# Reordering the first layer of a transformer kernel: heads in one list, first input groups on x before its token scale

### Which function is being tuned?

```python
hn = rms_norm(x, norm_mix_g[l])            # x * rsqrt(mean(x*x) + eps) * gain
u = hn @ w_in[l]
u_mla, u_fox, u_ssm, u_gate = jnp.split(u, split_at, axis=-1)
y_a = mla_branch(...) @ w_br_mla[l]        # low-rank q, kv; norms, up-projections, rope; 8 heads
y_b = fox_branch(...) @ w_br_fox[l]        # 8 heads with a forget gate from u_fox
y_c = ssm_branch(...) @ w_br_ssm[l]        # convolution, 16 state-space heads, norm
g = jax.nn.sigmoid(u_gate + b_gate[l]).reshape(Bsz, S, N_BRANCH, D_MODEL)
merged = g[:, :, 0] * y_a + g[:, :, 1] * y_b + g[:, :, 2] * y_c
x = x + merged @ w_out[l]
x = x + conv_ffn(rms_norm(x, norm_ffn_g[l]), ...)
...                                        # two more layers; both also read keys and values of mem
```

### Which lines change?

Four things, all in the first layer.

1. The first groups, `min` and `min2`, take x with its gain but without the token scale (`xrh`, `xrl`); the scale is multiplied in when VectorE empties the bank. The scaled x is split again (`again`) for `fqk` and what follows. The 24 columns of `fdt` move into the zero columns of `min2`.
2. The constants that are needed first land alone; x and the first load of `min` land in alternating quarters, are split by quarters, and `min` 0 is multiplied quarter by quarter. Twelve matmuls on constants come before.
3. The norm of mem, `trig` (in four pieces, the sine as a step of its own) and the up-projections stand between the groups of `fqk`, `fv` and `memkv`; `uq`, `uk` and `uv` come in runs of two to four groups.
4. The heads of `fox`, `mla` and `ssd` form one list of 32; beside a transposition `xt` or a `cb`, a dense group is made in two halves.

```diff
+EARLY = P + 3
...
-    st = norm("x1") + [("g", "fdt", 0)]
-    st += [("g", "min", 0), ("ft",)] + norm("mem") + [("g", "min", 1), ("g", "min2", 0)]
-    st += [("g", "memkv", 0), ("trig",)] + [("g", "memkv", n) for n in range(1, 4)]
-    st += [("sq", "cq"), ("g", "fqk", 0), ("nm", "cq"), ("sq", "ckv"), ("g", "fqk", 1), ("nm", "ckv")]
-    st += [("sq", "f0"), ("g", "fqk", 2), ("nm", "f0"), ("sq", "f1"), ("g", "fqk", 3), ("nm", "f1")]
-    st += [("sq", "f2"), ("g", "fv", 0), ("nm", "f2"), ("sq", "f3"), ("g", "fv", 1), ("nm", "f3")]
-
-    up = [("g", "uq", n) for n in range(4)] + [("g", "uk", n) for n in range(4)]
-    up += [("g", "uv", 0), ("g", "uv", 1)]
-    for t, g in enumerate(up):
-        st += [g] + ([("sq", f"m{t}")] if t < 8 else []) + ([("nm", f"m{t - 1}")] if 1 <= t <= 8 else [])
-        st += [("rope", t - 2)] if t >= 2 else []
+    st = [("raw", 0), ("head", 0), ("raw", 1), ("head", 1), ("sq", "x1", 0), ("raw", 2), ("head", 2), ("sq", "x1", 1)]
+    st += [("raw", 3), ("head", 3), ("sq", "x1", 2), ("sq", "x1", 3), ("first",), ("ns", "x1", 0), ("nm", "x1")]
+    st += [("again", 0), ("again", 1), ("g", "min", 0), ("again", 2), ("again", 3), ("g", "min", 1), ("g", "min2", 0)]
+    st += [("rest",), ("sq", "cq"), ("g", "fqk", 0), ("nm", "cq"), ("sq", "ckv"), ("kr",), ("g", "fqk", 1), ("nm", "ckv")]
+    st += [("trig", 0), ("sq", "f0"), ("g", "fqk", 2), ("nm", "f0"), ("trig", 1)] + [("sq", "mem", i) for i in range(4)]
+    st += [("g", "uq", 0), ("g", "uq", 1), ("sq", "f1"), ("sq", "m0"), ("g", "fqk", 3), ("ns", "mem", 0), ("ns", "mem", 3), ("nm", "mem")]
+    st += [("nm", "f1"), ("ft",), ("trig", 2), ("trig", 3), ("sin",)]
+
+    st += [("g", "uq", 2), ("nm", "m0"), ("sq", "f2"), ("sq", "m1"), ("g", "uq", 3), ("g", "fv", 0), ("nm", "f2")]
+    st += [("rope", 0), ("nm", "m1"), ("sq", "f3"), ("sq", "m2"), ("g", "fv", 1), ("nm", "f3")]
+    st += [("rope", 1), ("nm", "m2"), ("sq", "m3"), ("g", "memkv", 0), ("rope", 2)]
+    st += [("g", "uk", 0), ("nm", "m3"), ("g", "uk", 1), ("sq", "m4"), ("g", "uk", 2), ("g", "uk", 3), ("rope", 3)]
+    st += [("nm", "m4"), ("sq", "m5"), ("g", "uv", 0), ("g", "uv", 1)]
+    for t in range(5, 8):
+        st += [("g", "memkv", t - 4), ("rope", t - 1), ("nm", f"m{t}")] + ([("sq", f"m{t + 1}")] if t < 7 else [])
...
-    first = [("g", "xbc", n) for n in range(6)] + [("g", "z", n) for n in range(2)]
-    st += ticks([("fox", h) for h in range(FOX_H)], lambda t: first[t:t + 1])
-    st += [("cb", 0), ("cb", 1)]
-
-    fill = [("g", "z", 2), ("g", "z", 3)] + [(("g", "gate", 4 + n), ("g", "brf", n))[m] for n in range(4) for m in (0, 1)]
-    st += ticks([("mla", h) for h in range(8)], lambda t: fill[t:t + 1] + ([("xt", t)] if t < 4 else []))
-    rest = [(("g", "gate", n), ("g", "brm", n))[m] for n in range(4) for m in (0, 1)]
-    rest += [("g", "gate", n) for n in range(8, 12)]
-
-    def ssd_fill(t):
-
-        out = rest[t:t + 1]
+    dense = [("g", "xbc", n) for n in range(6)] + [("g", "z", n) for n in range(4)]
+    dense += [(("g", "gate", 4 + n), ("g", "brf", n))[m] for n in range(4) for m in (0, 1)]
+    dense += [(("g", "gate", n), ("g", "brm", n))[m] for n in range(4) for m in (0, 1)]
+    dense += [("g", "gate", n) for n in range(8, 12)]
+
+    xt = {8: 0, 9: 1, 10: 2, 12: 3}
+
+    def beside(t):
+
+        out = dense[t:t + 1] + ([] if t else [("rope", 7)])
+        amid = ([("xt", xt[t])] if t in xt else []) + ([("cb", 0), ("cb", 1)] if t == 14 else [])
+        if amid:
+            out = [("half", *out[0][1:])] + amid + out
         for i in range(4):
-            if t == max(4 * i + 5, len(rest) + i):
+            if t == 16 + max(4 * i + 5, 14 + i):
                 out += [("sq", "ssm", i)] + ([("ns", "ssm", i)] if i < 3 else [])
         return out
 
-    st += ticks([("ssd", h) for h in range(SSM_H)], ssd_fill)
+    st += ticks([("fox", h) for h in range(8)] + [("mla", h) for h in range(8)] +
+                [("ssd", h) for h in range(SSM_H)], beside)
...
-            sp.dma_start(pos[NOPE:QK, :], pos_in).then_inc(pos_here, 16)
+            sp.dma_start(cst[:, 0:EARLY], cst_in[:, 0:EARLY]).then_inc(const_in, 16)
             sp.dma_start(par[:, :], par_in).then_inc(const_in, 16)
-            sp.dma_start(cst[:, :], cst_in).then_inc(const_in, 16)
             for i in range(4):
                 sp.dma_start(flat(x[:, 2 * i:2 * i + 2, :]), x_in[:, i * 2 * S:(i + 1) * 2 * S])\
                   .then_inc(x_here[i], 16)
-            done = set()
+                a = i * SLOT // 4
+                sp.dma_start(ring[:, 0, a:a + SLOT // 4], w["min"][0][:, a:a + SLOT // 4])\
+                  .then_inc(landed[0] if i == 3 else head_in[i], 16)
+            done = {("min", 0)}
...
-                if stage == "fdt":
-                    last = feature3(stage, i, 24, [(0, 24)], after("x1"))
-                elif stage in ("min", "fqk", "xbc", "z", "gate"):
-                    last = feature3(stage, i, 256, two3)
+                raw = (xrh, xrl)
+                if (stage, i) == ("min", 0):
+                    for quarter in range(4):
+                        pe.wait_ge(*((lo_ready, 1) if quarter == 3 else (head_low, quarter + 1)))
+                        for m in range(2):
+                            last = three(banks[g % RING][:, m * S:m * S + S],
+                                         lambda a, k: (w_hi, w_lo)[a][:, 0, k * 256 + m * P:k * 256 + (m + 1) * P],
+                                         lambda a, k: raw[a][:, k, :], range(2 * quarter, 2 * quarter + 2),
+                                         (lambda k: (normed, k // 2 + 1)) if m == 0 else None,
+                                         whole=quarter == 3, start=m == 0, skip_group_check=True)
+                    total_sums(("ns", "x1", 3))
+                elif stage == "min":
+                    last = feature3(stage, i, 256, two3, None, raw)
+                elif stage in ("fqk", "xbc", "z", "gate"):
+                    last = feature3(stage, i, 256, two3, after("again") if (stage, i) == ("fqk", 0) else None, None, half)
                 elif stage == "min2":
-                    last = feature3(stage, i, P + QK, [(0, P), (P, QK)])
+                    last = feature3(stage, i, P + QK, [(0, P), (P, QK)], None, raw)
...
             pe.wait_ge(const_in, 32)
+            for _ in range(12):
+                mm(Ob[:, 0:P], C("ones"), C("ones"), start=True, stop=True)
...
+            def head_high(i):
+
+                act.wait_ge(landed[0] if i == 3 else head_in[i], 16)
+                a, e = i * SLOT // 4, (i + 1) * SLOT // 4
+                A(w_hi[:, 0, a:e], ring[:, 0, a:e], ACT.Copy).then_inc(hi_ready if i % 2 else head_hi, 1)
...
+            def raw_high(i):
+
+                act.wait_ge(x_here[i], 16)
+                for c in (2 * i, 2 * i + 1):
+                    last = A(xrh[:, c, :], x[:, c, :], ACT.Identity, bias=C("zero"), scale=Pm("norm_mix_g", c))
+                last.then_inc(xh_ready, 1)
...
+            def head_rest(i):
+
+                dve.wait_ge(hi_ready if i % 2 else head_hi, i // 2 + 1)
+                a, e = i * SLOT // 4, (i + 1) * SLOT // 4
+                V.tensor_tensor(w_lo[:, 0, a:e], ring[:, 0, a:e], w_hi[:, 0, a:e], ALU.subtract)\
+                    .then_inc(lo_ready if i == 3 else head_low, 1)
...
+                if stage in ("min", "min2"):
+                    b, free = got(stage, i)
+                    if stage == "min":
+                        V.tensor_tensor(cqkv[:, 2 * i:2 * i + 2, :], b[:, :].rearrange("p (a t) -> p a t", a=2),
+                                        factor(S), ALU.mult).then_inc(free, 1)
+                        return
+                    V.tensor_tensor(acc[0:24, 0, 0:S], b[0:24, S:2 * S], rstd[0:24, 0:S], ALU.mult)
+                    V.tensor_tensor(mqk[NOPE:QK, 8, :], b[NOPE:QK, S:2 * S], rstd[NOPE:QK, 0:S], ALU.mult)
+                    V.tensor_tensor(cqkv[:, 4, :], b[:, 0:S], rstd[:, 0:S], ALU.mult).then_inc(free, 1)
+                    return
...
+            def again(i):
+
+                def rest(i):
+                    dve.wait_ge(again_hi, i + 1)
+                    V.tensor_tensor(pair(xl, i), sqr[:, i % 2 * 2 * S:(i % 2 + 1) * 2 * S], pair(xh, i),
+                                    ALU.subtract).then_inc(again_lo, 1)
+
+                if i >= 2:
+                    dve.wait_ge(again_lo, i - 1)
+                for c in (2 * i, 2 * i + 1):
+                    o = (i % 2 * 2 + c % 2) * S
+                    last = stt(sqr[:, o:o + S], x[:, c, :], Pm("norm_mix_g", c), rstd[:, 0:S], ALU.mult, ALU.mult)
+                last.then_inc(again_t, 1)
+                if i:
+                    rest(i - 1)
+                if i == 3:
+                    rest(3)
```

More of the change, by code:

```diff
@@ L81, in put @@
         parts.append(np.asarray(m, np.float32))
+    put("ones", one)
+    put("eps", np.full((P, 1), EPS))
+    put("one", np.ones((P, 1)))
+    put("zero", np.zeros((P, 1)))
     put("ident", row == col)
```

(113 more changed lines are left out.)

30 lines of the change are left out of this document (14 added, 16 removed).

### What did one profiled run look like?

How to read it: one execution, slowest core, us unless ns; L and a number is a source line. 1 busy time by engine, 2 the same in 40 slices (tenths; PEclk the granted TensorE clock), 3 DMA queues, 4 the chain that set the end, 5 groups by cost and what they waited for, 6 DMA issues and landing times.

```text
span 1268.8 us, 21747 instructions
## 1 busy us (share of the span) xinstructions
PE 1201.7 (95%) x8806; PEld 1108.3 (87%) x8806; DVE 765.5 (60%) x1195; ACT 591.0 (47%) x926; POOL 95.4 (8%) x112
## 2 busy tenths in 40 slices
PE   4799899979999989999998999999999999999997
PEld 3798368778988889999998799999999978999997
DVE  4524568544444769999557257776565534777653
ACT  4346445454325456565551144434556644443453
POOL 0100011100334002333000000000000000000000
PEclk9899889899999999999999999999999999999999
DMA  8152132203344245554552265544563205555452
GB/s 302 55 209 86 66 134 101 99 34 130 120 174 175 96 140 199 181 200 137 183 195 72 83 236 186 196 165 149 182 231 136 100 1 189 181 194 176 142 174 74
DMA packets 30221, 186.55 MB, mean 147 GB/s; under 512 B 3360, under 2 KB 3616, under 8 KB 14016
## 3 DMA queue, kind: packets, MB, share of 16 engines
q1 hardware_dynamic: 30144, 185.46, 41.5%
HBM read 184.40 MB, written 1.05 MB: 146 GB/s over the span
## 4 chain that ended last, share of the span: by engine, by line
PE 84%; DVE 7%; ACT 5%; issue 2%; DMA 1%; SPq 0%; DVEq 0%; ACTq 0%
PE bank L787 63%; PE bank L835 5%; DVE w_lo L1568 3%; PE bank L950 3%; PE O L1126 2%; ACT w_hi L1213 1%; PE bank L844 1%; PE bank L867 1%; PE T L1100 1%; DMA ring<-w_min 1%; PE S L768 1%; ACT xh L1327 1%; PE O L1130 1%; PE S L1093 1%; PE S L1069 1%
## 5 line engine op out<-in xcount | busy, mean ns | idle before, releaser
L1568 DVE TENSOR_TENSOR w_lo<-ring,w_hi 128x1024 fp32r<-128x1024 f32 (+4 forms) x338 | 362.8, 1114 | 236.5 <-ACT w_hi L1213 235.9
L787 PE MATMUL bank<-xh,w_hi 128*128 128x256 f32 (+2 forms) x1736 | 494.9, 285 | 4.0 <-DVE xl L1808 3.9
L787 PE MATMUL bank<-xl,w_hi 128*128 128x256 f32 (+2 forms) x1736 | 489.1, 282 | 0.0
L787 PE MATMUL bank<-xh,w_lo 128*128 128x256 f32 (+2 forms) x1736 | 489.0, 282 | 0.0
L1213 ACT ACTIVATE w_hi<-ring 128x1024 fp32r<-128x1024 f32 (+4 forms) x338 | 309.9, 965 | 382.2 <-PE bank L787 376.5
L787 PEld LDWEIGHTS bank<-xh,w_hi 128*128 128x128 f32 (+2 forms) x1736 | 326.5, 188 | 7.9 <-issue 6.2
L787 PEld LDWEIGHTS bank<-xl,w_hi 128*128 128x128 f32 (+2 forms) x1736 | 326.5, 188 | 0.9 <-issue 0.2
L787 PEld LDWEIGHTS bank<-xh,w_lo 128*128 128x128 f32 (+2 forms) x1736 | 326.3, 188 | 0.3
L787 PE MATMUL bank<-hid_hi,w_hi 128*128 128x256 f32 x528 | 148.4, 281 | 2.2 <-DVE w_lo L1568 2.2
L787 PE MATMUL bank<-hid_hi,w_lo 128*128 128x256 f32 x528 | 148.1, 280 | 0.0
L787 PE MATMUL bank<-hid_lo,w_hi 128*128 128x256 f32 x528 | 148.1, 280 | 0.0
(11 more groups left out here) (270 smaller groups left out, 1525.7 us busy)
## 6 DMA issues: line engine op xcount, KB each, us to landing
ring<-w_up SPq DMA_DIRECT2D x22, 1024.0 KB, 4.8
ring<-w_upa SPq DMA_DIRECT2D x22, 1024.0 KB, 5.0
ring<-w_upb SPq DMA_DIRECT2D x22, 1024.0 KB, 4.9
ring<-w_gate SPq DMA_DIRECT2D x12, 1024.0 KB, 5.8
ring<-w_down SPq DMA_DIRECT2D x16, 704.0 KB, 4.1
ring<-w_downa SPq DMA_DIRECT2D x16, 704.0 KB, 4.1
ring<-w_downb SPq DMA_DIRECT2D x16, 704.0 KB, 4.0
ring<-w_xbc SPq DMA_DIRECT2D x6, 1024.0 KB, 4.9
```

Of the source, the lines that this page charges most:

```text
L787: last = mm(out, lhs, rhs, start=(start and k == 0 and (a, b) == (0, 0)), **kw, stop=(whole and k == ks[-1] and (a, b) == (1, 0)))
L1568: last = V.tensor_tensor(w_lo[:, q % 2, a:e], raw[:, a:e], w_hi[:, q % 2, a:e], ALU.subtract)
```

### How long did it take before?

| what | value |
|---|---|
| time, median of 3 runs | 1274.64 us |
| the profiled execution's own time | 1270.64 us |
| its span | 1268.8 us |
| TensorE (PE) busy | 1201.7 us, 95% |
| VectorE (DVE) busy | 765.5 us, 60% |
| ScalarE (ACT) busy | 591.0 us, 47% |
| GpSimd (POOL) busy | 95.4 us, 8% |
| chain that ended last | PE 84%, DVE 7%, ACT 5%, issue 2%, DMA 1% |
| TensorE's granted clock, mean | 0.983 of full speed |
| read from HBM | 184.40 MB |

### Faster or slower?

Change in run time: -2.5%.

The changed kernel takes 1241.49 us, the median of 4 runs (1239.75 to 1242.64), beside 1273.83 us for the kernel before (4 runs, 1271.64 to 1275.09): a ratio of 0.9752, 95% interval 0.9726 to 0.9778, or 32.3 us less. The profiled execution took 1240.54 us, with a span of 1238.7 us and a mean granted clock of 0.987.

A forecast was written before the change was run, and what follows sets the result against it. The prediction took TensorE, its work plus its waits, to bound the first layer. Savings of 23 + 12 + 16 = 51 us, less 3 us given back, led to 1227 us, range 1208 to 1246.

The forecast's parts named there:

- The start: First groups up to fqk: earlier products bring 13 us at min 0's end, mem's norm moved behind fqk 10: 23 us.
- The up-projections: Stretch 121.67 to 171.28 us: about 14 us of waiting on short steps hides between groups except some 2: 12 us.
- The heads: Idle and slow clock at 240 to 280 us, shorter stalls to 315 us, part of the tail near 410: 16 us.
- Given back: VectorE's added evacuations, second split of scaled x and mem norm, in program order inside a shorter stretch, cost 3 us.
- The strongest way to the other side: First 130 us: VectorE's queue holds TensorE, about 30 groups lose 2 us each, near 1285 us; chance of slower 0.03.

### Why it came out as it did

The forecast was 1227 us, in a range of 1208 to 1246, against a measured 1241.49: the direction and the range hold, the gain of 32.3 us is two thirds of the 47 forecast. The main cause of what was measured: TensorE bounds the first layer, and the change took away its long waits for two norms and the work of a small group (21.5 us up to the end of fqk 0, the first group on the scaled x), and most of its waits beside the heads, above all for the copies of xt (13.05 us from the first fox scores to the sums of the ssm norm behind the heads). The third place from which time was to come, the up-projections, gave 0.6 us instead of 12, and that is where most of the missing gain went.

**The start: 23 us forecast, 21.5 measured, but for partly other reasons.** Products were to begin near 9 us and min 0 to end near 17; they began at 10.18 and ended near 17.9. The forecast put 13 us on raw x with quarters, counted at the end of min 0, and 10 on the norm of mem. At that place 12.7 us did come back (30.57 to 17.9). Three kernels split it by the end of fqk 0, with memkv taken off:

| kernel | fqk 0 ends at | step |
|---|---|---|
| before | 59.82 us | |
| before, mem's norm moved alone | 47.93 us | 11.9 us for mem's norm |
| changed, but min and min2 on scaled x | 43.62 us | 4.3 us for the fdt group, quarters and early constants |
| changed | 38.29 us | 5.3 us for raw x |

So of the 12.7 us at the end of min 0 only 4.3 + 5.3 = 9.6 are left three groups later, and raw x alone keeps 5.3; mem's norm gave 11.9 instead of 10. (Counted along the changed kernel, it is 12.7 us at the end of min 0 and 8.8 behind it.) That the sum of 23 came out near 21.5 is in part luck, since the two misses offset each other. With scaled x the four first groups start 8.8 us later, but run without a wait, since their splits are ready; with raw x, TensorE waits 2.4 us for the first weights' quarters, half of it ahead of the first product, and 1.8 us between groups for VectorE's splits.

**The up-projections: 12 us forecast, 0.6 measured. This step failed.** The prediction said that the short sum, rstd, gain and rotate steps hide between groups of 5.6 to 6.9 us "except for some 2 us". They did hide: from 97.62 us to the first fox scores at 149.18 us the chain is TensorE's alone. But another row of short steps was put between the same groups. From 64 to 84 us the chain of the changed kernel (start, duration, what) runs through ScalarE and VectorE almost alone:

```profile
64.47 0.48 ACT lnv L1412
...
65.04 0.52 ACT rstd L1421
...
65.58 3.27 DVE mem L1883 x8
...
68.87 0.73 ACT rstd L1421
...
72.97 0.43 DVE acc L1694
...
79.01 1.28 ACT L1232
80.31 2.00 ACT w_hi L1251 x2
82.31 0.58 ACT lnv L1412
...
83.60 0.71 ACT sqr L1377
84.36 2.08 PE S L1064 x2
```

It reads: mem's rstd (the reciprocal root of a norm; f0 to f3 are the norms behind fqk, m0 to m7 those of the up-projections), eight scales of mem (3.27 us), f1's rstd, the softplus between two engines, eight angle steps (72.97 to 77.8), the sine (1.14 us from 77.85), a load of ScalarE's function table (79.01), and only then the split of fv 1's weights (`w_hi`, 80.31), m0's rstd and f2's squares, for which TensorE waits. An earlier table load, at 71.93 us, is hidden while ScalarE waits for the angles. In the kernel before, the same sine (63.04 us, between loads at 61.74 and 64.20) stood beside memkv, where the chain is TensorE's alone from 54.19 to 87.44 us, so there it cost nothing. Busy time by 4 us in the same kernel (us of PE, PEld, DVE, ACT, POOL, then the granted clock, DMA share and GB/s):

```profile
76.00:80.00 4.00, 1.48 (x13) 1.28 (x11) 1.71 (x4) 2.13 (x2) 0.82 (x1) 1.00 0.61 250
80.00:84.00 4.00, 0.00 (x0) 0.00 (x0) 2.61 (x3) 3.90 (x6) 0.00 (x0) 0.53 0.00 0
84.00:88.00 4.00, 3.64 (x4) 0.68 (x4) 1.61 (x3) 2.81 (x5) 0.00 (x0) 0.50 0.76 262
88.00:92.00 4.00, 4.00 (x13) 2.71 (x13) 2.92 (x5) 1.64 (x3) 0.00 (x0) 0.50 0.00 0
92.00:96.00 4.00, 4.00 (x28) 4.00 (x28) 0.55 (x1) 0.99 (x2) 0.00 (x0) 0.77 0.00 0
```

TensorE waits 6.9 us, and then works at the lower of its two levels, 1.2 GHz, until about 94 us: three pairs of small products take 5.9 instead of 2.9 us and fv 1 takes 7.39 instead of 5.70. Together that is 6.9 + 3.0 + 1.7, about 11.6 us, against the 14 us that the forecast had counted as waiting in the up-projections before (by its sum all the lost time, slow clock included: 0.83 in 140 to 180 us). That the angles and the sine held TensorE is shown by a run: with half of the angles moved behind uq 3 and the sine behind fv 0, fv 1 followed without a wait and the kernel took 1234.5 us, 7 us less (8.5 by the ratios to the kernel before). Only about half of the 11.6 us came back by the first fox scores (5.65 us), since ScalarE still loads two tables and takes the sine, 3.74 us, ahead of the next norm. What the scales of mem and the softplus, which stand in the same chain, add to the wait was not run by itself.

The same happened in a smaller change: with mem's norm, memkv and the angles moved alone in the kernel before, 11.9 us were gained at fqk 0, and 2.75 were left at the fox scores: 5.5 us went where mem's squares now stood, 3.6 us between the first up-projection and the fox scores. Every engine takes its steps in the order of the one list, so a chain of short steps moved out of one wait can make another, unless it fits under groups that are ready to run.

The table loads can be read beside the notes: the Trainium skill, page "ScalarE: Activation LUTs", section "What ACT_TABLE_LOAD costs", counts about 1283 ns for the load and about 1380 ns for a drain. Here each load takes 1.28 us, as stated; the sine ends at 78.99 us, the load starts at 79.01 and the next instruction at 80.31, so no drain shows ahead of it or behind it, and the measurement decides.

**The heads: 16 us forecast, 13.05 measured; the cause was named too broadly.** The forecast said "One list and half groups take most of it". The halves are worth something in either order of the heads, the single list only once the halves are there. Four kernels, with the rest of the change the same: medians, ratios to the kernel before beside them, and the time from the first fox scores to the ssm norm's sums by the trace (253.3 us in the kernel before):

| | whole groups beside xt | halves |
|---|---|---|
| three lists | 1251.87 us, 0.9825, 251.3 us | 1244.04 us, 0.9777, 244.2 us |
| one list | 1254.17 us, 0.9842, 252.5 us | 1241.49 us, 0.9752, 240.3 us |

The list alone brings nothing. The halves alone bring 7.8 us by the medians, 6.1 by the ratios and 7.1 by the trace, where the list then adds 4.0; the remaining 2.0 of the 13.05 were there with three lists and whole groups. In one list the halves bring 12.7 us by the medians and 12.2 by the trace; cb, drained between two lists before, now stands beside a group, and with whole groups TensorE waited 2.8 us behind it. (With three lists, the kernel with halves also has its fourth xt one tick later.) The forecast put all 6.5 us of transpositions behind xt's copies into 240 to 280 us; 4.9 lie there, and the third wait, 1.6 us, ends at 283.27. ScalarE copies xt only after it has split the next weights and emptied a bank, and the second half of the cut group runs for 2.85 us meanwhile.

**Given back: 3 us forecast, for VectorE's added work.** The medians are 2.8 us short of the 35.15 us gained up to the ssm norm's sums. That the two numbers are close is luck: no run shows VectorE's work as the cause, and no single cause is shown: behind the heads the same code took 844 to 852 us in eight profiles. One part is visible in the changed kernel's profile: the clock stands at 0.66 in 410 to 414 us, behind a short wait, where the kernel before had the full clock behind the like wait; that costs about 1.5 us (36 products in 6.04 instead of 4.55 us).

The strongest way to the other side, VectorE's queue holding TensorE behind every group, did not come: VectorE was busy for 770.8 instead of 765.5 us in all, and TensorE's waits for other engines in the first 130 us are the 6.9 us in one place and 4.2 us for the splits of the first weights.

### What carries over to other kernels?

Before short steps are moved under dense groups, count the serial chain that lands between two groups on each engine that takes its steps in one order, and ask which split, sum or bank stands behind it in the queue: the price here was that chain's length less the work which TensorE had ready, and then the slower clock. A group cut in two halves around a small step with a slow release was worth more here (7.1 us by the trace) than a longer list with no seams (4.0 us, and nothing without the halves). A start that looks bound by one norm can be bound by its splits right behind, so moving the first product earlier (8.8 us) is not what comes out (5.3 us).

### What did the runs show of the hardware?

A wait can cost more than its length. In the changed kernel TensorE's granted clock was 1.00 while it worked up to 77 us, fell while it waited, stood at 0.50 in 84 to 92 us although TensorE was busy again, and was back at 1.00 from 94 us; 6.9 us of waiting cost another 4.7. The Trainium skill, page "TensorE: Matmul & The Clock Gate", section "Part 1: The HAM clock gate", says that "the default state is throttled, and activity releases the throttle"; these rows agree. Not every wait is followed by a slow stretch: in the kernel before, TensorE had work for 7.1 of 12 us at 406 to 418 us, in pieces, and the clock stayed at 1.00.

At the very start the clock column says 1.00 in both kernels, but the products tell otherwise: in the kernel before the first 16 products of fdt started 0.21 us apart and later ones 0.12, while in the changed kernel, behind 12 matmuls on constants that took 5.14 us, min 0's second product started 0.22 us behind its first and the following ones 0.12 us apart. That would make the early matmuls worth about 1.5 us, an estimate from these spacings; this part was not run by itself. They did not help where TensorE then waited: with min and min2 on the scaled x and the same twelve matmuls, TensorE stood still for 3.8 and 3.5 us behind them, the granted clock was 0.50 at the start of min 0, and its first 17 products started 0.21 us apart.
